# Order of the SyncE requests at the turn from the up-projection to the down-projection of the first feed-forward layer

## The edit

The down weights' blocks 3, 4 and 5 (`load(u)`) are requested one behind the other ahead of the first spilled pair. Before, blocks 4 and 5 stood behind the second spilled pair and behind residual tiles 1 to 4. Residual tile 1 now stands between the first and the second spilled pair, tile 2 behind the store of the last hidden tile, tile 3 behind blocks 6 and 7, and tiles 4 to 7 behind the third spilled pair. Number, size and waits of the requests are unchanged; only the order differs.

```diff
             load_hidden(3)
             load_residual(0)
-            load(3)
+            for u in range(3, 6):
+                load(u)
             load_hidden_pair(0)
-            for u in range(3, 6):
-                if u > 3:
-                    load(u)
-                load_residual(2 * u - 5)
-                load_residual(2 * u - 4)
-                if u == 3:
-                    load_hidden_pair(1)
-                    store_hidden(FT - 1)
-            load_residual(KT - 1)
+            load_residual(1)
+            load_hidden_pair(1)
+            store_hidden(FT - 1)
+            load_residual(2)
             load(6)
             load(7)
+            load_residual(3)
             load_hidden_pair(2)
+            for m in range(KH, KT):
+                load_residual(m)
             pairs_at, third = U["f1_down1"], U["f1_down2"]
             load(pairs_at + 1)
             load(pairs_at + 3)
```

## What the kernel has to compute

```python
D_MODEL, SEQ = 1024, 1024
D_FF = ((8 * D_MODEL // 3 + 127) // 128) * 128          # 2816 = 22 tiles of 128

def swiglu(h, w_gate, w_up, w_down):
    return (jax.nn.silu(h @ w_gate) * (h @ w_up)) @ w_down

# first_block, the part that the change touches
x = x + 0.5 * swiglu(rmsnorm(x, ffn1_norm[l]), ffn1_w_gate[l], ffn1_w_up[l], ffn1_w_down[l])
# ... then token mixing (retention, differential attention), cross attention, a second swiglu
# second_block: pooling mixer and a last norm
```

## Where the time went without the edit

| what | value |
|---|---|
| time, median of 3 runs (lowest to highest) | 1186.72 us (1183.33 to 1203.59) |
| time of the profiled execution | 1184.47 us |
| its span, slowest core (all 8 cores) | 1182.7 us (1178.4 to 1182.7) |
| TensorE matmuls busy | 1169.3 us (99%) |
| VectorE busy | 668.2 us (56%) |
| ScalarE busy | 409.3 us (35%) |
| chain that ended last | TensorE 96%, VectorE 2%, issue 1% |
| TensorE busy, 480 to 500 us, granted clock | 16.38 of 20.00 us, 0.91 |
| TensorE busy, 400 to 480 us, granted clock | all of it, 1.00 |

### One profiled run, no edit

How to read it: one execution, slowest core, us unless ns; L and a number is a source line. 1 busy time by engine, 2 the same in 40 slices (tenths; PEclk the granted TensorE clock), 3 DMA queues, 4 the chain that set the end, 5 groups by cost and what they waited for, 6 DMA issues and landing times.

```text
span 1182.7 us, 15803 instructions; the slowest of 8 cores (1178.4 to 1182.7 us)
## 1 busy us (share of the span) xinstructions
PE 1169.3 (99%) x6444; PEld 1016.5 (86%) x6444; DVE 668.2 (56%) x926; ACT 409.3 (35%) x644; POOL 90.3 (8%) x83
## 2 busy tenths in 40 slices
PE   8999999999999999899999999999999999999998
PEld 7878888888888888788888888988888999999997
DVE  5897666666666666975325564264389332221063
ACT  6853433333333343443113410233065333000123
POOL 0000000000000000000002331040100431000100
PEclk9999999999999999999999999999999999999999
DMA  9523132222213267333312151244025875888872
GB/s 271 206 73 107 54 107 70 91 91 70 107 54 118 61 180 244 116 100 126 107 41 65 65 185 43 85 137 120 15 90 173 259 246 173 271 268 255 282 236 76
DMA packets 48656, 160.74 MB, mean 136 GB/s; under 512 B 5816, under 2 KB 7736, under 8 KB 48456
## 3 DMA queue, kind: packets, MB, share of 16 engines
q1 hardware_dynamic: 45648, 153.06, 40.1%
q10 hardware_dynamic: 2936, 6.67, 2.1%
HBM read 144.06 MB, written 12.06 MB: 132 GB/s over the span
## 4 chain that ended last, share of the span: by engine, by line
PE 96%; DVE 2%; issue 1%; DMA 0%; ACT 0%; POOL 0%; DVEq 0%; SPq 0%; ACTq 0%; POOLq 0%
PE ps L688 21%; PE ps L689 21%; PE ps L690 21%; PE ps L792 19%; PE ps L801 2%; PE ps L802 2%; PE ps L803 2%; PE ps L1056 1%; PE ps L1005 1%; PE ps L939 1%; PE ps L809 1%; PE ps L810 1%; PE ps L811 1%; PE ps L1103 1%; PE ps L978 1%
## 5 line engine op out<-in xcount | busy, mean ns | idle before, releaser
L688 PE MATMUL ps<-op,wa 128*128 128x512 f32 x592 | 230.8, 390 | 0.3 <-ACT kept L1252 0.3
L689 PE MATMUL ps<-op,wa 128*128 128x512 f32 x592 | 230.3, 389 | 0.0
L690 PE MATMUL ps<-op,wa 128*128 128x512 f32 x592 | 230.3, 389 | 0.0
L688 PEld LDWEIGHTS ps<-op,wa 128*128 128x128 f32 x592 | 111.1, 188 | 24.0 <-ACT kept L1252 0.7
L690 PEld LDWEIGHTS ps<-op,wa 128*128 128x128 f32 x592 | 111.1, 188 | 23.3
L689 PEld LDWEIGHTS ps<-op,wa 128*128 128x128 f32 x592 | 111.1, 188 | 23.1 <-issue 0.2
L1213 ACT ACTIVATE w_hi<-raw 128x1024 fp32r<-128x1024 f32 (+3 forms) x55 | 47.7, 875 | 131.0 <-PE ps L690 61.8
L1252 ACT ACTIVATE kept<-ps 128x512 f32<-128x512 f32 x80 | 47.8, 597 | 98.6 <-PE ps L690 98.6
L1659 DVE TENSOR_TENSOR w_lo<-raw,w_hi 128x1024 fp32r<-128x1024 f32 (+3 forms) x54 | 61.8, 1150 | 33.2 <-ACT w_hi L1213 33.1
L1723 DVE TENSOR_TENSOR wa<-waf,wa 128x2048 fp32r<-128x2048 f32 x20 | 45.8, 2292 | 48.9 <-ACT wa L1230 48.9
L1994 DVE SCALAR_TENSOR_TENSOR xt<-ps,xt 128x1024 f32<-128x1024 f32 x24 | 29.3, 1222 | 52.6 <-PE ps L690 52.6
(11 more groups left out here) (389 smaller groups left out, 2453.3 us busy)
## 6 DMA issues: line engine op xcount, KB each, us to landing
hidden_spill<-T SPq DMA_DIRECT2D x22, 512.0 KB, 8.1
raw_up<-in_w_gate SPq DMA_DIRECT2D x20, 512.0 KB, 6.3
raw_up<-in_w_up SPq DMA_DIRECT2D x20, 512.0 KB, 7.3
raw<-in_w_down SPq DMA_DIRECT2D x26, 384.0 KB, 3.5
T<-hidden_spill SPq DMA_DIRECT2D x14, 512.0 KB, 5.2
raw_more<-in_w_up SPq DMA_DIRECT2D x10, 512.0 KB, 5.0
raw_late<-in_w_gate SPq DMA_DIRECT2D x9, 512.0 KB, 4.9
raw_late<-in_w_up SPq DMA_DIRECT2D x9, 512.0 KB, 5.0
```

Of the source, the lines that this page charges most:

```text
L688: pe.matmul(dst, w[0], x_hi, start=first, stop=False, skip_group_check=True)
L689: pe.matmul(dst, w[0], x_lo, start=False, stop=False, skip_group_check=True)
L690: return pe.matmul(dst, w[1], x_hi, start=False, stop=last, skip_group_check=True)
```

## Expected

TensorE was taken to bound the kernel; 3.6 us of wait and 6 x 0.24 us of slow matmuls gave -5 us, cut to -4.5, so 1181 us, range 1177 to 1187.

## Measured

The kernel needs nearly the same time, 0.22% less.

The change makes the kernel a little faster: the ratio to the time before is 0.9978, with a 95% interval of 0.9968 to 0.9987. That is 2.6 us of 1184.9 (interval 1.5 to 3.8). It rests on six of the twelve runs after, between 1180.94 and 1183.32 us (the profiled one at 1180.94), and on ten of the twelve before, between 1183.33 and 1186.72. In the other six runs after, cores of one die ran at a lower granted clock (1198.82 to 1368.49 us, which lifts the plain median of all twelve to 1191.07); such runs, which the kernel before has as well, are in no comparison here.

What follows compares the result with a forecast made beforehand.

Steps and rivals of the forecast that it cites:

- TensorE's wait at the turn: Ahead of the seven-product chunk, TensorE waits 3.62 us for a low weight part of VectorE; claimed to go.
- The sum: At the seven-product chunk: 3.6 us of wait plus 6 x 0.24 us of slow matmuls, 5.0 us, the most to win.
- -5 us: Whole kernel: the wait and slow matmuls ahead of the seven-product chunk go, nothing else added on TensorE's path.
- -4.5: Whole kernel: the -5 us less some left over, as another core ends last or a smaller wait comes back.
- The step that put the wait down to block 4: VectorE's down-weight work: 7.66 us idle up to 451.79, since block 4 was requested only at 444.82, makes the low part late.
- its backlog: VectorE's work up to the low part made at 482.61; going on at about 444, it gets 7 to 8 us shorter.
- The sums of weights start near 464: VectorE's sums of the weight blocks, at 473.54 before, were estimated to start near 464 us.
- the strongest way to a slower kernel: Third pair and residual tiles 4 to 7 delay the weight sums; TensorE waits 6 to 8 us, time about 1190 us.

## Review

### Why the prediction was right in its direction, and too large

**The main cause: TensorE's wait at the turn went, as the prediction said.** Before, TensorE stood idle ahead of the seven-product chunk on all eight cores, for 0.66 to 3.62 us (mean 2.03), until VectorE had made a low weight part. After the change it is idle there for 0.00 on all eight. The mean span fell by 2.9 us: 2.0 are this wait, 0.4 matmuls that ran at a lower clock behind it on two cores, and 0.3 a shorter start in that execution, which the change does not touch; 0.2 are left over. Where the down weights' blocks 4 and 5 were instead requested still later, the same wait grew to 6.8 to 8.6 us and the time rose by some 8 us. So the wait sets the time in both directions.

**The sum was right for its core.** It had 3.6 us of wait and 1.4 of matmuls at the lower clock, 5.0 together. That core's span fell from 1182.7 to 1176.0, by 6.7 us, of which 1.3 are a shorter start in that execution (3.33 to 2.06 us idle in the first 100). The other 5.4 stand against the sum's 5.0.

**The size for the whole kernel was wrong: "-5 us", cut to "-4.5" for another core.** The measured gain is 2.6 us (ratio 0.9978). The time is that of the slowest of eight cores. The profile was of a core that had the longest wait, 3.62; the mean wait was 2.03, and only two cores, with waits of 2.97 and 3.62, ran slower matmuls behind it. Once the wait is gone, the core that ends last is one with a bad start: in the profile after, the two slowest (1179.1 us) were idle for 4.27 and 4.03 us in the first 100 us and for nothing at the turn. The start's waits, 2.0 to 4.7 us by core and on other cores in each profile, are no matter of this change. The deduction for another core should have been about half of the sum, not a tenth.

**The step that put the wait down to block 4 was wrong.** The prediction said that VectorE came late because block 4 of the down weights was requested late, and that with blocks 4 and 5 early its backlog would be 7 to 8 us shorter. With these two blocks early and everything else as before, VectorE did go on at 443 to 446 us, but then it stood idle for 5.3 to 9.5 us ahead of block 6, which has to pass five residual tiles (2.5 MB). It had waited for block 6 in the kernel before too, last of all, on every core (0.5 to 2.8 us), and from there to the low part that TensorE needs it was 17.9 us with no idle time. So the landing of block 6 set the end before. With the blocks alone VectorE's idle time fell from 8.9 to 7.2 us on the mean core, and TensorE still waited on five of the eight cores (mean 0.60, at most 2.58). That the wait went everywhere is owed also to the residual tiles' move, which the prediction did not count for block 6. Some 7.0 us of VectorE's idle time in this stretch are free: with the chunk's own weight blocks requested ahead of residual tiles 4 to 7 as well, VectorE was never idle there and the low part was ready 7.0 us early. It had 7.5 to 10.5 us of idle time before the change and 3.1 to 6.1 after.

**A row was misread on the way.** The prediction had block 4 requested at 444.82 us. That row is block 5's. The requests of blocks 4 and 5 on the profiled core before, and then ScalarE's rounding of block 4:

```profile
441.48 1.54 SPq L546 DMA_DIRECT2D raw<-in_w_down  x1
...
444.82 0.62 SPq L546 DMA_DIRECT2D raw<-in_w_down  x1
```

```profile
451.12 0.63 ACT L1213 ACTIVATE w_hi<-raw 128x512 fp32r<-128x512 f32 x1 [9.60 <-DMA raw<-in_w_down]
```

The hole of 7.66 us was a landing of nearly 10 us behind the 1.5 MB of the second pair and the store. With the residual tiles moved and the blocks left in their place, block 4 was rounded at 446.8 to 451.0 us, as late as before. The remedy is the same (ask ahead of these), so this did not spoil the direction.

**"The sums of weights start near 464" was 1 to 6 us off.** They started at 465.1 to 469.6, after 3.1 to 6.1 us of waiting for their own blocks behind the third pair and four residual tiles. The prediction had named this burst as the strongest way to a slower kernel. It was at work, but it took only slack: with the chunk's own blocks requested ahead of the tiles the sums started at 461.9 to 465.1, and TensorE's busy time between 400 and 520 us was 120.00 us in both.

**Which half of the change does it** the prediction left open. Both do. The blocks moved alone left 0.60 us of mean wait, the residual tiles alone 0.29, both together none; the three times (ratios 0.9972, 0.9974 and 0.9978, each to about 0.001) are not told apart. The two halves meet in block 6, which comes early only when less stands ahead of it.

### What to carry to other kernels

Where several cores must end, read the wait that a change removes on every core, not on the profiled one: here the slowest core was one where two independent waits added up, and taking one of them away left the other one's worst core in charge. On the engine that comes late, look for its last wait and not for its longest: the longest was ahead of block 4, but with that block early VectorE waited for block 6 instead. In a single request queue, count the bytes that stand ahead of a small, urgent transfer: by core, 256 KB were in use 6.8 to 9.6 us after their request behind 1.5 MB, and 13.8 to 16.8 us after it behind 4 MB. Moving a bulk transfer away from one urgent request puts it ahead of the next one, so look who stands behind it now, and how much slack it has.

### What the runs showed of the hardware that I had not expected

A wait of TensorE can cost more than its length. Before the change, at the turn to the seven-product chunk, core 4 waited 2.36 us for VectorE and went on at full clock; core 1 waited 2.97 us and soon went on at half. The same stretches of both, first core 1, then core 4 (granted clock is the third number from the end):

```profile
482.00:484.00 2.00, 2.00 (x6) 1.58 (x7) 2.00 (x3) 0.00 (x0) 0.00 (x0) 0.60 0.50 101
484.00:486.00 2.00, 2.00 (x7) 1.59 (x6) 1.53 (x2) 0.16 (x1) 0.00 (x0) 0.54 1.04 341
486.00:488.00 2.00, 2.00 (x10) 1.63 (x9) 0.69 (x1) 0.46 (x2) 0.00 (x0) 1.00 0.97 233
```

```profile
482.00:484.00 2.00, 2.00 (x10) 1.58 (x10) 2.00 (x3) 0.00 (x0) 0.00 (x0) 1.00 0.59 157
484.00:486.00 2.00, 2.00 (x10) 1.66 (x9) 1.95 (x3) 0.60 (x1) 0.00 (x0) 1.00 1.04 406
```

In the 4 us from 482 to 486 core 1 starts 10 matmuls and core 4 starts 17 (a row counts a matmul in every stretch that it touches). The clock stood at 0.50 to 0.60 there on core 1, close to the lower of its two levels, 1.2 of 2.4 GHz; the slower matmuls cost it 1.7 us beside the wait. The Trainium skill, "TensorE: Matmul & The Clock Gate", section "Part 1: The HAM clock gate", says that the low clock is the default state and that activity releases it; these rows agree, as the clock fell behind an idle time of the engine and went back to 1.00 while it was at work.

The length of the wait alone does not tell whether the clock falls. With only the residual tiles moved, core 2 waited 2.00 us and then ran at 0.50 from 484 to 486 us; with only the blocks moved, core 0 waited 2.58 us and stayed at 1.00. Their rows, in this order:

```profile
484.00:486.00 2.00, 2.00 (x6) 1.58 (x5) 1.97 (x3) 0.00 (x0) 0.00 (x0) 0.50 0.90 313
```

```profile
484.00:486.00 2.00, 2.00 (x9) 1.64 (x10) 2.00 (x3) 0.00 (x0) 0.00 (x0) 1.00 0.41 84
```

In the kernel with the later blocks such stretches came once or twice on every core, and made it some 3 us slower than its waits alone.
